# Moving one DRAM copy of the residual behind a weight load in SyncE's queue

### Which function is being tuned?

```python
def swiglu_half(x, pre_g, w_gate, w_up, w_down, post_g):
    h = rms_norm(x, pre_g)
    u = jax.nn.silu(h @ w_gate) * (h @ w_up)
    return x + 0.5 * rms_norm(u @ w_down, post_g)

def run_layer(x, pos, token_mix, ff1, mix, ff2):
    x = swiglu_half(x, *ff1)
    ...
    merged = jnp.concatenate([h_m.reshape(B, S, M_WIDTH), attn.reshape(B, S, A_WIDTH)], axis=-1)
    x = x + rms_norm(merged @ w_out, mix_post_g)
    x = swiglu_half(x, *ff2)
    return x, new_state
```

### What was edited?

The copy of X to DRAM is issued when the loop over jobs has issued the loads of job 0 and job 1 (r == 1). In the second block it is now issued after the loads of job 2 (`NPLAIN` is 2). In the first block it stays where it was. The loads of job 2, whose issue follows the loads of job 1 in program order, no longer come behind the copy's wait for X.

```diff
@@ -582,7 +582,7 @@  def ffn_sp(sp, f, wg, wu, wd, spill_x):
                     lo, hi = CHUNKS[x]
                     sp.dma_start(RAWP[:, s, 0:4 * (hi - lo) * P].rearrange("p (k c) -> p k c", c=2 * P),
                                  dv[:, 2 * lo:2 * hi, 2 * q * P:2 * (q + 1) * P]).then_inc(f["raw"][s].sem, 16)
-                if r == 1:
+                if r == (1 if f is ff[0] else NPLAIN):
                     spill_x()
                 if r == NJ - 2:
                     sp.wait_ge(*f["used"].at(nth_product(GJOB[JF - 1], P3)))
```

### Where does the old version spend its time?

How to read it: one execution, slowest core, us unless ns; L and a number is a source line. 1 busy time by engine, 2 the same in 40 slices (tenths; PEclk the granted TensorE clock), 3 DMA queues, 4 the chain that set the end, 5 groups by cost and what they waited for, 6 DMA issues and landing times.

```text
span 1228.5 us, 22114 instructions
## 1 busy us (share of the span) xinstructions
PE 1182.8 (96%) x8466; PEld 1119.2 (91%) x8466; DVE 929.3 (76%) x1398; ACT 639.4 (52%) x1250; POOL 94.3 (8%) x124
## 2 busy tenths in 40 slices
PE   7999999999999999999998999969999999999997
PEld 6999999999989799999965679949999999999986
DVE  7998999999989735544367551258998999899986
ACT  5665655565565422232376342325665655555565
POOL 2000000000000005404034001100000000000000
PEclk9999999999999999999999899989999999999999
DMA  8224223323333322323201001231143143223232
GB/s 258 76 67 134 80 91 105 104 69 105 104 125 106 71 69 69 86 69 79 70 12 48 1 1 35 69 111 52 53 138 104 52 122 103 87 87 104 87 129 78
DMA packets 162549, 104.72 MB, mean 85 GB/s; under 512 B 16907, under 2 KB 160352, under 8 KB 161936
## 3 DMA queue, kind: packets, MB, share of 16 engines
q1 hardware_dynamic: 161344, 101.50, 28.4%
q0 software_dynamic: 1088, 1.84, 0.5%
q10 hardware_dynamic: 16, 0.00, 0.0%
HBM read 95.06 MB, written 8.27 MB: 84 GB/s over the span
## 4 chain that ended last, share of the span: by engine, by line
PE 84%; DVE 8%; ACT 2%; issue 2%; DMA 2%; SPq 0%; DVEq 0%; ACTq 0%
PE PS L638 52%; PE PS L391 17%; PE PS L680 4%; PE PS L2272 2%; PE PS L2243 2%; DMA RAWP<-in_ff_w_up 1%; PE PS L2258 1%; PE PS L423 1%; ACT WQ_HI L739 1%; PE PS L1966 1%; PE PS L409 1%; PE PS L1618 1%; DVE SB L786 1%; DMA XIN<-in_x_prompt 1%; PE PS L436 1%
## 5 line engine op out<-in xcount | busy, mean ns | idle before, releaser
L638 PE MATMUL PS<-HHI,WQ_HI 128*128 128x288 f32 x1120 | 331.5, 296 | 0.0
L638 PE MATMUL PS<-HLO,WQ_HI 128*128 128x288 f32 x1120 | 330.4, 295 | 0.0
L638 PE MATMUL PS<-HHI,WQ_LO 128*128 128x288 f32 x1120 | 329.3, 294 | 0.0
L739 ACT ACTIVATE WQ_HI<-SB 128x512 fp32r<-128x512 f32 (+2 forms) x288 | 164.2, 572 | 102.5 <-DVE SB L786 50.7
L638 PEld LDWEIGHTS PS<-HHI,WQ_LO 128*128 128x128 f32 x1120 | 210.9, 188 | 0.0
L638 PEld LDWEIGHTS PS<-HLO,WQ_HI 128*128 128x128 f32 x1120 | 210.2, 188 | 0.0
L638 PEld LDWEIGHTS PS<-HHI,WQ_HI 128*128 128x128 f32 x1120 | 209.9, 187 | 0.3 <-issue 0.2
L638 PE MATMUL PS<-UHI,WQ_HI 128*128 128x288 f32 x616 | 183.7, 298 | 7.7 <-DVE ULO L852 2.9
L638 PE MATMUL PS<-ULO,WQ_HI 128*128 128x288 f32 x616 | 181.5, 295 | 0.0
L638 PE MATMUL PS<-UHI,WQ_LO 128*128 128x288 f32 x616 | 181.1, 294 | 0.0
L739 ACT ACTIVATE WQ_HI<-RAWP 128x512 fp32r<-128x512 f32 (+2 forms) x216 | 121.8, 564 | 31.4 <-PE PS L638 23.5
(11 more groups left out here) (383 smaller groups left out, 2159.2 us busy)
## 6 DMA issues: line engine op xcount, KB each, us to landing
RAWP<-in_ff_w_gate SPq DMA_DIRECT2D x44, 512.0 KB, 4.0
RAWP<-in_ff_w_up SPq DMA_DIRECT2D x44, 512.0 KB, 5.3
RAWP<-in_ff_w_down SPq DMA_DIRECT2D x24, 768.0 KB, 4.3
RAW<-in_w_in SPq DMA_DIRECT2D x21, 512.0 KB, 3.8
x_spill<-X SPq DMA_DIRECT2D x2, 2304.0 KB, 9.0
XOLD<-x_spill SPq DMA_DIRECT2D x2, 2304.0 KB, 9.5
RAWP<-in_ff_w_down SPq DMA_DIRECT2D x8, 512.0 KB, 3.4
RAW<-in_w_out SPq DMA_DIRECT2D x8, 512.0 KB, 4.0
```

The source lines that it names most:

```text
L638: last = nc.tensor.matmul(PS[:, bank, 0:HT], w, h, start=i in (P1, P7, P2) and k == 0 and s == 0, stop=k == n - 1 and s == 2, skip_group_c ...
L739: nc.scalar.activation(wide(WQ_HI[:, i], n), src, ACT.Copy).then_inc(f["w_hi"].sem, 1)
```

### What were the times without the change?

| what | value |
|---|---|
| median of 3 executions | 1229.52 us (1228.07 to 1236.48) |
| span of the profiled execution | 1228.5 us |
| TensorE busy | 1182.8 us, 96% of the span |
| VectorE busy | 929.3 us, 76% |
| ScalarE busy | 639.4 us, 52% |
| DMA, mean over the span | 104.72 MB, 85 GB/s |
| chain that ended last: TensorE, VectorE, DMA | 84%, 8%, 2% |

### Did it help?

New time over old: 0.9883, so faster.

| | median | runs | range |
|---|---|---|---|
| kernel before | 1230.62 us | 4 | 1228.07 to 1236.48 us |
| changed kernel | 1218.50 us | 4 | 1216.83 to 1220.42 us |

The medians lie 12.1 us apart, a quotient of 0.990. The ratio, an estimate of its own and not that quotient, is 0.9883, with a 95% interval of 0.9853 to 0.9912. The spans of the profiled executions are 1228.5 and 1218.3 us.

What follows compares the result with a forecast made beforehand. The prediction took a transfer, job 2's weights held behind the copy of X, to bound the second block's start. 10.5 us plus about 1.1 us gave 11.6 us: 1229.5 - 11.6 = 1217.9 us, 8 times in 10 between 1215.0 and 1220.5 us.

Steps and rivals of the forecast that it cites:

- a transfer, not TensorE, bounds the start of the second block: Start of second feed-forward block: job 2's weights wait behind the copy of X; second half takes 10.56 us, TensorE idles 10.47 us.
- the weights, issued as soon as job 0 is split: Job 2's two loads can go at 791.40 us, some 18 us before X is done, landing long before VectorE asks.
- VectorE's sums would still end ahead of the root: After X, VectorE's sums run about 809.1 to 811.8 us; reciprocal at about 813.2 instead of 823.68 us, 10.5 us less.
- the ten matmuls that spread the reciprocal over the partitions: Ten spreading matmuls behind the reciprocal: 2.69 us after idle time, 1.53 us after work; about 1.1 us more gain.
- everything behind the spread shifts by the same amount: Behind the spreading matmuls, where TensorE bounds, all work was to shift by the whole 11.6 us.
- the copy, now behind the loads, keeps nothing waiting nearby: Copy of X, now second after job 2's loads: nothing nearby waits for it; no size given.
- TensorE might keep the slow pace for some 35 us: First jobs' work at the spread's slower pace adds about 27 us, ending near 1245 us; slower by over 1%: 0.04.
- The sum of 11.6 us: Second block's start: 10.5 us from the earlier reciprocal and about 1.1 us from the faster spread.
- over or under 1%: Whole kernel: almost exactly 1% less; chances faster by over 1% 0.40, within 1% 0.56, slower by over 1% 0.04.

### Why the prediction came true

The main cause: VectorE takes its work in program order, and in the kernel before its three sums of the third job's (job 2's) weights stood in front of the reciprocal, which is made from the root of the RMS norm and which TensorE waited for. SyncE had issued those weights only behind the copy of X, so the root was ready at 813.14 us and the reciprocal began at 823.60 us, as the third sum ended, 10.46 us later. With the copy behind the weights it begins 0.04 us after the root. With SyncE's order left as it was and only the three sums put behind the reciprocal, the kernel took 1219.47 us against 1230.63 us of before. The distance from the start of the root's second part (L417) to job 2's first products was then 30.32 us, exactly as in the changed kernel (30.32) and 11.60 us less than before (41.92). With both edits it is 30.32 us again.

Point by point:

- That a transfer, not TensorE, bounds the start of the second block: right. The chain's 2% of DMA is gone, and TensorE's share of it rose from 84 to 87%.
- That the weights, issued as soon as job 0 is split (forecast 791.40 us), would be there long before VectorE asks: right. They were issued at 792.20 and 792.62 us, and the first sum started at 809.82 us with no idle time.
- That VectorE's sums would still end ahead of the root, so that the root is the next limit and the gain 10.5 us: right. The sums ended at 812.48 us, the root at 813.91 us; the gain there is 10.46 - 0.04 = 10.42 us.
- That the ten matmuls that spread the reciprocal over the partitions gain 1.1 us more by TensorE's pace: right, 2.69 us at a granted clock of 0.50 before and 1.52 us at 1.00 after, 1.17 us. With TensorE kept at work through all but 1.48 us of the wait of the kernel before, and nothing else changed, these matmuls took 1.53 us at 1.00, and the way from the reciprocal to job 2's products was the same 1.17 us shorter.
- That everything behind the spread shifts by the same amount: nearly. In the profiled execution 0.6 us were given back behind job 2's first products. The lead over the kernel before falls in one step, from 10.82 us at ScalarE's L919 near 879 us to 10.10 us at its next one near 916 us, and stays at 10.1 us to the last. There the chain of the changed kernel holds one load of 5.93 us (issued at 890.23 us) that the chain of the kernel before does not hold. The change is not needed for that: with TensorE kept at work through the wait, and SyncE's order as before, the same load is in the chain with 5.33 us. With the sums moved it took 6.14 us, with both edits 6.17 us. From job 2's first products to the chain's first matmul behind that load it is 53.08 or 53.09 us plus the load's time in all four traces, so the load sets this stretch. Why it took longer in three of them is open.
- That the copy, now behind the loads, keeps nothing waiting nearby: right, it is in no step of the chain.
- That TensorE might keep the slow pace for some 35 us (1245 us), a length that no row gave: it did not. The granted clock was 1.00 from 810 to 880 us.
- The sum of 11.6 us is what the trace shows from the root to job 2's products (11.60 us). The forecast of 1217.9 us rested on a median of 1229.5 us for the kernel before, and the measured times were 1230.62 and 1218.50 us. That the total came within 0.6 us is luck in part: the four times of the kernel before lie up to 8.4 us apart, and the gain was 12.1 us between the medians and 10.2 us between the profiled spans. Whether it is over or under 1% stays open: 0.99 lies inside the interval, 0.9853 to 0.9912.

One thing the prediction did not separate: the weights were late for two reasons of about equal size. With SyncE still waiting for all of X but issuing the loads ahead of the copy, the second load took 5.56 us instead of 10.56 us and the root waited 4.78 us instead of 10.46 us. So 5.7 us came from the copy of 2,304 KB using the DMA engines first, and 4.8 us from the wait for X. That order was worth 4.5 us in its trace up to job 2's products; the kernel took 1226.94 us against 1230.63 us, a difference that the times alone do not tell from nothing. Each of these waits was read in one execution.

### What carries over to other kernels?

A queue in program order passes a wait on to everything behind it. Here it happened twice: SyncE's wait for X held loads that did not need X, and VectorE's wait for the loads held a reciprocal that did not need them. So look at a long idle row not only for what ended it but for what stood ready behind it: here the root, 10.46 us before its use. Either queue could be mended, and the gain was the same: from the root to job 2's products 30.32 us instead of 41.92 us, with either edit alone or with both. Add the clock that TensorE loses in the pause (1.17 us here) to the length of the pause (10.42 us).

### What did the runs show of the hardware?

The scatter of the times goes with TensorE's granted clock, without any change of the kernel: of 17 executions of the kernel before, the fastest (1226.48 us) had a mean granted clock of 0.993 and the slowest (1238.83 us) 0.981. One place where it differs is the mixer, whose code is the same in all six kernels. Their traces, one of each, have a granted clock of 0.64 to 1.00 there between 680 and 700 us. The kernel with the sums moved alone, and then the one with both edits:

```profile
680.00:700.00 20.00, 20.00 (x91) 14.32 (x90) 7.93 (x26) 5.71 (x20) 0.00 (x0) 0.64 0.00 1
```

```profile
680.00:700.00 20.00, 20.00 (x127) 14.31 (x126) 12.03 (x38) 8.06 (x28) 0.00 (x0) 0.98 0.00 1
```

A mean of 0.64 against 0.98 over 20 us is an estimated 6.8 us of full-speed work, and the root of the second block came at 818.49 us in the one and at 812.25 us in the other, 6.2 us apart. The spans of these two executions were 1224.9 and 1217.2 us. So the distance between two marks around the change (30.32 us in all three kernels without the pause) told a difference of a microsecond in one execution, where 4 to 17 executions of each kernel left a 95% interval of 0.5 to 0.7% (some 7 us) from end to end. It tells only what happens between the marks.

A shorter pause also did not bring a cheaper restart, in one execution of each: after 4.79 us of idle time, with the loads ahead of the copy, the granted clock was 0.50 for 2.7 us and then 0.54 for 4.0 us; after 10.47 us, in the kernel before, it was 0.50 for 2.7 us and then 0.79 for 2.6 us.
